# A bf16 copy of the merge weights, stored once and loaded through the sync queue

## What was changed

While chunk 0 uses its eight tiles, the sync engine stores each landed bf16 tile into an internal tensor `wmb` in device memory. The loads of chunks 1, 2 and 3 read that tensor, without conversion, and are issued by the sync engine at the same place of `order`; GpSimd issues only the eight loads of chunk 0. A load waits besides for the stores: of the buffer it overwrites (tiles 3 to 10) and of the tile it reads.

```diff
--- before.py
+++ after.py
@@ -99,6 +99,7 @@
     x1s = nc.dram_tensor("x1s", [T + ND, D], F32, kind="Internal").ap()
     hsp = nc.dram_tensor("hsp", [2, 128, 8, 512], BF16, kind="Internal").ap()
     ysp = nc.dram_tensor("ysp", [2, 128, 4, 512], BF16, kind="Internal").ap()
+    wmb = nc.dram_tensor("wmb", [8, 128, 24, 128], BF16, kind="Internal").ap()
 
     with contextlib.ExitStack() as es:
         def sem(name):
@@ -352,6 +353,8 @@
                 pair = (2 * b, 2 * b + 1)
                 for dm in pair:
                     out += [("g", "G", c, dm), ("g", "H", c, dm)]
+                    if c == 0:
+                        out += [("i", "wst", dm)]
                     if c == 3:
                         out += [("g", "S3", dm)]
                 out += [("gap", 1), ("i", "sig", c, b)]
@@ -652,7 +655,8 @@
         zb_made, e2_made, s2_made, pf_made, tot_made, w2_step, ew_made, wz_made, wz_zeroed = (
             sem("zb_made"), sem("e2_made"), sem("s2_made"), sem("pf_made"), sem("tot_made"), sem("w2_step"),
             sem("ew_made"), sem("wz_made"), sem("wz_zeroed"))
-        wm_land = [sem("wm_land%d" % i) for i in range(3)]
+        wm_land, wmb_land = [sem("wm_land%d" % i) for i in range(3)], [sem("wmb_land%d" % i) for i in range(3)]
+        wmb_out = [sem("wmb_out%d" % i) for i in range(3)]
         wo_land, wao_land, wd_land, gfin_land = sem("wo_land"), sem("wao_land"), sem("wd_land"), sem("gfin_land")
         hload_land, yload_land = [sem("hload_land%d" % i) for i in range(2)], [sem("yload_land%d" % i) for i in range(2)]
         sig_made, m_made = sem("sig_made"), sem("m_made")
@@ -704,6 +708,15 @@
                 y_used[u % 4] += 1
                 fins += 1
                 y_no[it] = (u % 4, y_used[u % 4], fins)
+
+
+        def wm_landed(n):
+            if n < 8:
+                return wm_land[n % 3], 16 * (n // 3 + 1)
+            return wmb_land[n % 3], 16 * len(range(8 + (n - 8) % 3, n + 1, 3))
+
+        def wm_stores(n):
+            return wmb_out[n % 3], 16 * len(range(n % 3, n + 1, 3))
 
 
         def cols(s):
@@ -765,7 +778,7 @@
                         pe.wait_ge(vTm_land, 16 * 8)
                 elif kd == "G":
                     n = 8 * key[1] + key[2]
-                    pe.wait_ge(wm_land[n % 3], 16 * (n // 3 + 1))
+                    pe.wait_ge(*wm_landed(n))
                     if key[1] >= 2 and key[2] == 0:
                         pe.wait_ge(hload_land[key[1] % 2], 16)
                 elif kd == "A":
@@ -1476,10 +1489,11 @@
                     pool.wait_ge(*done("q", 3, 3))
                     pool.wait_ge(hspill_out, 16 * 2)
                     pool.dma_start(out=wo_t, in_=wo_in).then_inc(wo_land, 16)
-                elif kd == "wm":
-                    n = 8 * it[1] + it[2]
+                elif kd == "wm" and it[1] == 0:
+                    n = it[2]
                     if n >= 3:
-                        pool.wait_ge(*done("B", (n - 3) // 8, (n - 3) % 8))
+                        pool.wait_ge(*done("B", 0, n - 3))
+                        pool.wait_ge(*wm_stores(n - 3))
                     pool.dma_start(out=wm_t[n % 3], in_=wm_in[it[2]]).then_inc(wm_land[n % 3], 16)
                 elif kd == "madd":
                     c, dm = it[1:]
@@ -1554,6 +1568,17 @@
                     sp.wait_ge(yspill_out, 16 * 2)
                     sp.dma_start(out=hT[c % 2], in_=hsp[c - 2]).then_inc(hload_land[c % 2], 16)
                     sp.dma_start(out=ycT[c % 2], in_=ysp[c - 2]).then_inc(yload_land[c % 2], 16)
+                elif kd == "wst":
+                    n = it[1]
+                    sp.wait_ge(*wm_landed(n))
+                    sp.dma_start(out=wmb[n], in_=wm_t[n % 3]).then_inc(wmb_out[n % 3], 16)
+                elif kd == "wm" and it[1] >= 1:
+                    n = 8 * it[1] + it[2]
+                    if n < 11:
+                        sp.wait_ge(*wm_stores(n - 3))
+                    sp.wait_ge(*wm_stores(it[2]))
+                    sp.wait_ge(*done("B", (n - 3) // 8, (n - 3) % 8))
+                    sp.dma_start(out=wm_t[n % 3], in_=wmb[it[2]]).then_inc(wmb_land[n % 3], 16)
                 elif kd == "xm":
                     c, tl = it[1:]
                     xi = 4 * c + tl
```

## What the kernel has to compute

```python
def gated_merge(o_att, y_conv, g_att, g_conv, w_att_out, w_conv_out, w_o):
    y_a = jnp.einsum('bte,ed->btd', o_att.reshape(b, t, D_ATT).astype(dt), w_att_out)
    y_b = jnp.einsum('bte,ed->btd', y_conv, w_conv_out)
    m = jax.nn.sigmoid(g_att) * y_a + jax.nn.sigmoid(g_conv) * y_b
    return jnp.einsum('btd,de->bte', m, w_o)
...
# g_att, g_conv: columns 3072-4096 and 4096-5120 of h @ w_in (D_MODEL = 1024)
xp = xp + gated_merge(o_att, y_conv, ga, gb, w_att_out[l], w_conv_out[l], w_o[l])
xp = xp + swiglu(rms_norm(xp, norm_ffn[l]), w_gate[l], w_up[l], w_down[l])
```

## Where the time went without the edit

| what | before |
|---|---|
| time, median of 3 runs | 1778.53 us (1778.1 to 1792.03) |
| profiled execution, its own time | 1778.78 us |
| its span, slowest core | 1777.0 us |
| busy: TensorE, VectorE, ScalarE, GpSimd | 80%, 53%, 39%, 39% |
| GpSimd's DMA queue (software) | 164.35 MB, 44.8% of 16 engines' span |
| sync queue (hardware) | 66.07 MB, 11.4% |
| read from device memory | 299.14 MB |
| share of the chain that ended last in loads of `w_m` | 2% |
| DMA share, 480 to 560 us | 0.68 |
| DMA share, 560 to 760 us | 0.59 |
| DMA share, 760 to 1000 us | 0.80 |
| TensorE's granted clock in these three stretches | 0.83, 0.92, 0.95 |

### One profiled run, no edit

How to read it: one execution, slowest core, us unless ns; L and a number is a source line. 1 busy time by engine, 2 the same in 40 slices (tenths; PEclk the granted TensorE clock), 3 DMA queues, 4 the chain that set the end, 5 groups by cost and what they waited for, 6 DMA issues and landing times.

```text
span 1777.0 us, 23058 instructions; the slowest of 8 cores (1750.8 to 1777.0 us)
## 1 busy us (share of the span) xinstructions
PE 1423.8 (80%) x6844; PEld 566.6 (32%) x6844; DVE 947.7 (53%) x1521; ACT 693.8 (39%) x839; POOL 691.0 (39%) x536
## 2 busy tenths in 40 slices
PE   2587488887657878796999895689929889999998
PEld 1243233222212222232332232334303334444443
DVE  4478559899648879776555554522202235211122
ACT  1121035666537767676566774210101122211111
POOL 1129648888237877776344401131303300000000
PEclk9698789999979989998999998899959899999999
DMA  9424634444175665565999726557998844343221
GB/s 178 127 66 136 143 102 150 151 145 161 42 165 131 159 160 185 184 156 122 190 179 147 124 91 147 113 92 155 180 171 135 139 108 144 94 74 72 46 95 60
DMA packets 67436, 231.88 MB, mean 130 GB/s; under 512 B 8486, under 2 KB 8742, under 8 KB 62710
## 3 DMA queue, kind: packets, MB, share of 16 engines
q0 software_dynamic: 46224, 164.35, 44.8%
q1 hardware_dynamic: 21094, 66.07, 11.4%
HBM read 299.14 MB, written 28.45 MB: 184 GB/s over the span
## 4 chain that ended last, share of the span: by engine, by line
PE 54%; DVE 13%; DMA 13%; issue 10%; ACT 5%; POOL 2%; SPq 1%; DVEq 0%; ACTq 0%; POOLq 0%
PE ps L871 16%; PE ps L876 9%; DMA arena<-cache_v,arena 6%; PE ps L849 6%; PE ps L826 4%; DVE arena L1136 3%; DMA arena<-x 3%; PE ps L944 3%; PE ps L968 2%; PE ps L852 2%; PE ps L837 2%; PE ps L932 2%; DVE arena L1138 2%; PE ps L909 2%; DMA arena<-w_m 2%
## 5 line engine op out<-in xcount | busy, mean ns | idle before, releaser
L1461 POOL TENSOR_TENSOR arena<-arena 128x1024 f32<-128x1024 f32 x128 | 301.7, 2357 | 121.2 <-DVE arena L1146 74.6
L871 PE MATMUL ps<-arena 128*128 128x512 bf16 (+1 forms) x1760 | 328.8, 344 | 0.0
L1037 ACT ACTIVATE arena<-ps,arena 128x1024 bf16<-128x1024 f32 (+1 forms) x160 | 164.3, 1027 | 181.1 <-PE ps L945 178.1
L849 PE MATMUL ps<-arena 128*128 128x512 bf16 x768 | 200.4, 408 | 34.3 <-DMA arena<-w_m 31.6
L1398 POOL DMA_INDIRECT arena<-cache_v,arena x128 | 131.4, 1027 | 207.2 <-PE ps L837 176.0
L871 PEld LDWEIGHTS ps<-arena 128*128 128x128 bf16 x1760 | 148.4, 99 | 180.5 <-issue 24.6
L1011 ACT ACTIVATE arena<-ps,arena 128x1024 f32<-128x1024 f32 (+1 forms) x160 | 164.2, 1027 | 103.9 <-PE ps L913 63.1
L1103 ACT ACTIVATE arena<-ps 128x512 f32<-128x512 f32 (+1 forms) x110 | 56.3, 512 | 364.8 <-PE ps L871 336.1
L1334 DVE TENSOR_TENSOR arena<-ps,arena 128x512 bf16<-128x512 f32 (+1 forms) x110 | 62.5, 584 | 255.1 <-PE ps L871 254.1
L876 PE MATMUL ps<-arena 128*128 128x512 bf16 (+1 forms) x748 | 163.2, 379 | 0.0
L1151 DVE TENSOR_REDUCE arena<-arena 128x16 f32<-128x1024 f32 x128 | 155.2, 1213 | 13.2 <-POOL arena L1461 13.1
(11 more groups left out here) (144 smaller groups left out, 1679.3 us busy)
## 6 DMA issues: line engine op xcount, KB each, us to landing
arena<-w_m POOLq DMA_DIRECT2D x32, 768.0 KB
arena<-w_gu POOLq DMA_DIRECT2D x22, 1024.0 KB, 8.2
arena<-x SPq DMA_DIRECT2D x32, 512.0 KB, 3.6
arena<-x1s SPq DMA_DIRECT2D x32, 512.0 KB, 6.3
x1s<-arena SPq DMA_DIRECT2D x16, 512.0 KB
y<-arena SPq DMA_DIRECT2D x16, 512.0 KB, 2.9
arena<-w_d POOLq DMA_DIRECT2D x2, 2816.0 KB, 41.9
kp<-arena SPq DMA_DIRECT2D x16, 256.0 KB
```

Source lines behind the costliest of these rows:

```text
L849: return pe.matmul(out, w[:, off + n, :], rhs[:, n, :], start=st, stop=sp_)
L871: return pe.matmul(out[:, 0:nn], w[:, 0 if kd == "fg" else 1, n, (f % 2) * 128:(f % 2) * 128 + 128], h2[:, n, c0:c0 + nn], start=st, stop=sp_)
L1037: act.activation(w_t[s % 2][:, :, cols(s):512], pz(s)[:, :, cols(s):512], AF.Exp, bias=sbb[:, h:h + 1]).then_inc(wt_made, 1)
L1461: pool.tensor_tensor(k3, k3, qb_t.unsqueeze(1).broadcast_to([128, TK, 512]), ALU.mult).then_inc(k_multiplied, 1)
```

## Measured

New time over old: 0.9955, so close to no change.

| | before | after |
|---|---|---|
| time, median of 20 runs | 1782.76 us | 1777.42 us |
| ratio after / before, 95% interval | | 0.9955 [0.9938, 0.9972] |

The change makes the kernel faster by 0.45%, some 8 us of 1782.76 (lower and upper bound 5 and 11 us). Some executions are slowed by a lower clock on some of the cores (in the profiled one of the changed kernel cores 6 and 7 had 0.84 and 0.83 from 1190 to 1500 us, core 3 had 0.91): the ratio leaves such executions out, the medians of 20 do not, and of this profile cores 0 to 5 are read. Core 3 or core 1 of both kernels is shown.

A forecast was written before the change was run, and what follows sets the result against it. The prediction followed TensorE, which waits for a merge weight tile only twice, and held that GpSimd does not bind there. Gains of 2 us (last merge) and 2 to 4 us (gathers) were summed to minus 5 us; forecast 1773 us, range 1761 to 1786.

The forecast's parts named there:

- The wait in the last merge: TensorE's second wait for a merge weight tile: the step shrinks from 7.7 us to 5 or 6, gaining 2 us.
- The wait for the first tile: TensorE's 24.5 us wait for the first merge weight tile, loaded on GpSimd's queue as before: claimed to remain.
- Less traffic from chunk 1 on, 2 to 4 us: 24 x 0.75 MB less to read frees DMA engines, which may shorten waits of the sample's gathers by 2 to 4 us.
- The stores on a queue with room: Eight added stores, about 8 us each, some 67 us of transfer on the sync queue, given no cost in the sum.
- the strongest way to a slower kernel: The stores hold up the key gathers, for which GpSimd already waits 40.7 us; slower by over 1%: 0.08.
- the slower case: A third of the stores' 67 us on the path would give 1800 us; slower by over 1%: 0.08.

## Afterwards

### Why the prediction was right, and where its sum was not

The forecast was 1773 us, no change by over 1%, from a sum of minus 5 us; measured were 1777.42 us against 1782.76, with a ratio of 0.9955 [0.9938, 0.9972], by which it is some 8 us faster. The direction and the size of the whole held, but that is in part luck: the measured time is a larger gain less a loss that the forecast put at nothing.

**Main cause.** Each load of a merge weight tile stood in GpSimd's program behind the addition of the same step. In the last merge (of chunk 3, after the attention) that addition waited for VectorE, so on one core a load went out 7.0 us after its buffer was free, and TensorE stood idle for 7.3 us (7.0 to 7.7 on the eight cores); the sync queue issues it 0.1 us after. With the load merely moved ahead of the addition in the old kernel (float32 source, conversion and GpSimd's queue as they were, no stores), the ratio was 0.9943 [0.9918, 0.9967] and the last merge fell from 100.3 to 94.2 us (90 to 93 on six of eight cores). That is as much as the whole change brings, within the intervals. The bf16 copy and the other queue are not needed for it.

**The wait in the last merge: right place, wrong size.** The forecast counted the step from GpSimd's addition on (1.22 us, then 6.45 us of load), left the load's time in the chain, and so made the gain 2 us. It named the place behind the addition; its time for the new load, about 5.5 us, was right as well (5.3 measured). What was mis-sized is the start of the delay: not the addition's own 1.2 us but the time that the addition waited. An issue 7 us earlier hides the whole load behind the matmuls in between. The term measured 9 to 10 us: 7.3 of idle time, and 2.5 because the sixteen matmuls behind it took 6.11 us at a granted clock of 0.58 and take 3.61 at 1.00.

**The wait for the first tile stays.** Right: 24.3 us before and 23.0 after on the same core, for a load that did not move.

**Less traffic from chunk 1 on, 2 to 4 us.** Not refuted, not shown by itself. The attention behind the first chunk's merge took 398.6 to 402.6 us in the four profiled executions in which GpSimd issues these loads, and 396.0 to 398.7 in the four in which the sync queue does (means over the cores); the difference is about as large as the scatter.

**The stores on a queue with room: the step that failed.** The forecast gave them no cost, though it took about 8 us for each (8.6 measured) and named their delay of the key gathers as the strongest way to a slower kernel. That delay is there. With the stores alone, merge 0 (of chunk 0, in which the stores are made; from its first matmul to its first output projection) took 169.4 us, against 156.2 and 160.1 us in two executions of the kernel before; with the whole change it took 167.7, without the stores 161.8, with every store made twice 176.0. Stores from a tile that no load overwrites leave it at 165.8, so it is the traffic and not the waiting for a store. GpSimd's waits for key gathers, mean of six cores from 480 to 680 us, were 39.3 us without stores, 46.1 with eight and 61.3 with sixteen, all with the loads moved. The Trainium skill says in "DMA: Bandwidth & Descriptors", section "Issuing engines are not separate DMA queues", that copies started by different engines run on the same 16 DMA engines and interleave. The traces agree: stores on the sync queue lengthen the waits for gathers on GpSimd's, by the numbers above. Whether the gathers lose their time on those engines or in device memory, no run tells apart.

**What reached the end.** Not the price of 22 us that the forecast gave to the slower case. The eight stores alone moved the time by a ratio of 1.001 [0.9985, 1.0034]; the second eight took it from 0.9955 to 0.9998, some 8 us by the two ratios. Between 2 and 8 us of a merge 0 longer by 6 to 13 are therefore paid at the end. The time goes by the slowest core; the mean of the eight cores' spans, over the executions behind the ratios, tells the stores' cost more sharply. It was 1773.9 us for the kernel before and 1778.1 with the stores alone, 4.2 us more (give or take 1.8); with the loads moved it was 1762.5 without stores and 1768.0 with stores from another tile, 5.5 more (give or take 2.7). Where the rest of the longer merge 0 is taken up was not found; part of it may be the scatter of single profiled executions. By the same mean the issue ahead of the addition alone gains 8.5 us (1765.4), and the moved loads without stores 11.4. What makes the 2.9 us between these two, the lighter traffic or something else, no run shows by itself. The account: 11.4 us for the moved loads, most of it for the earlier issue, less 4 to 6 for the stores, makes 6 to 7 of the 8 us measured.

### What to carry to other kernels

Look for what a DMA issue stands behind in its engine's program: a load that only needs a free buffer should not follow an instruction that waits for something else. When a chain shows a load right behind an instruction, go back to the moment when the buffer came free and count the gain from there; here the lower clock behind the idle time added a third to it. Extra transfers on a queue with room were not free here, where gathers on another queue set the pace: take their price from the DMA share and the waits for gathers in that stretch.

### What was not expected of the hardware

After an idle wait of 7.3 us, sixteen 128x512 matmuls took 6.11 us at a granted clock of 0.58, and 3.61 us without the wait: the wait cost a third more than its own length. Stores to device memory on the sync queue, 768 KB each, raised the DMA share in one 120 us window from 0.57 to 0.64 and 0.73, and each eight of them made the stretch around it some 6 to 13 us longer, though the only waits for them in the trace are the sync queue's own, 14.8 us in all on core 3 between 485 and 670 us.
